# Gated linear attention two heads at a time, and all DeltaNet inputs beside the local attention

### Which function is being tuned?

```python
def hybrid_layer(x, ...):
    h = rmsnorm(x, mix_norm_g)
    proj = h @ w_in
    (gla_q, gla_k, gla_v, gla_r, gla_lr, att_q, att_k, att_v,
     gdn_q, gdn_k, gdn_v, gdn_z, gdn_a, gdn_b, merge) = split_columns(proj, IN_WIDTHS)
    o_gla = gla_mixer(gla_q, gla_k, gla_v, gla_r, gla_lr, gla_w_gate_up, gla_b_gate, gla_norm_g)
    o_att = chunk_band_attention(att_q, att_k, att_v, att_rel_bias)
    o_gdn = gated_deltanet(gdn_q, gdn_k, gdn_v, gdn_z, gdn_a, gdn_b, gdn_conv_w, gdn_a_log,
                           gdn_dt_bias, gdn_norm_g)
    gates = jax.nn.sigmoid(merge.astype(F32)).reshape(b, s, N_BRANCHES, D_MODEL)
    y = (gates[:, :, 0] * (o_gla @ w_branch_gla) + gates[:, :, 1] * (o_att @ w_branch_att)
         + gates[:, :, 2] * (o_gdn @ w_branch_gdn))
    x = x + y @ w_out
    ...

def gla_mixer(q, k, v, r, gate_lr, w_gate_up, b_gate, norm_g):      # 4 heads of 128, chunks of 64
    log_a = jax.nn.log_sigmoid(gate_lr @ w_gate_up + b_gate) / GLA_GATE_NORM
    gc = jnp.cumsum(to_chunks(log_a, GLA_HEADS), axis=3)
    def step(state, inp):
        q_, k_, v_, g_ = inp
        diff = jnp.where(causal[:, :, None], g_[:, :, :, None, :] - g_[:, :, None, :, :], -jnp.inf)
        scores = jnp.einsum('bhik,bhijk->bhij', q_, jnp.exp(diff) * k_[:, :, None, :, :])
        o = q_ * exp(g_) @ state + scores @ v_
        state = exp(g_last) * state + (k_ * exp(g_last - g_))^T @ v_
        return state, o
    ...
    return gated_head_rmsnorm(o, r, norm_g, GLA_HEADS)
```

### Which lines change?

The GLA gets two sets of its buffers and takes heads 0 and 1 in step, then heads 2 and 3 in step beside the outputs of 0 and 1, then the outputs of 2 and 3. The gate input gr2 is no longer produced alone but as the first part of the GLA's filler, and the DeltaNet tiles 0 to 7 leave that filler. All sixteen DeltaNet tiles are the filler of the local attention, with their scratch in `S[0..2]`. The GLA's output is written over its gate tiles (40 to 43) and read from there by the merge; DeltaNet tiles 12 to 15 move to buffers 16 to 19. The main loops have 56 steps before and 34 after for the GLA, and 32 for the attention in both.

```diff
-        self.GD = list(range(20, 28)) + list(range(36, 44))
+        self.GD = list(range(20, 28)) + list(range(36, 40)) + list(range(16, 20))
...
 def pe_block2
-        drain(self.pe_linear(e, "gr2", n_in, range(GR, GR + 4), U, um))
 
         def att_inputs():
+            yield from self.pe_linear(e, "gr2", n_in, range(GR, GR + 4), U, um, fine=True)
             yield from self.pe_linear(e, "aq", n_in, range(AQ, AQ + 4), U, um, fine=True)
             yield from self.pe_linear(e, "ak", n_in, range(AK, AK + 4), U, um, fine=True)
             yield from self.pe_token_major(e, "av", n_in, AV, U, um)
-        fill = itertools.chain(att_inputs(), self.pe_gdn_inputs(e, U, um, range(8), "S71"))
-        pump(self.pe_gla(e), fill, 0.85)
+        fill = att_inputs()
+        pump(self.pe_gla(e), fill, 1.0)
         drain(fill)
         self.pe_meet(e, "met1")
-        fill = self.pe_gdn_inputs(e, U, um, range(8, 16), "S1")
-        pump(self.pe_attention(e), fill, 0.8)
+        fill = self.pe_gdn_inputs(e, U, um, range(16))
+        pump(self.pe_attention(e), fill, 1.05)
         drain(fill)
         self.pe_meet(e, "met2")
-        fill = self.pe_merge(e, U, um, [(0, 16), (1, 28)])
+        fill = self.pe_merge(e, U, um, [(0, 40), (1, 28)])
...
+    def gla_sets(self):
+        t, S = self.t, self.S
+        return ([t(44), t(69), t(22), t(23)], [t(50), t(72), t(24), t(25)], [[t(46), t(47)], [t(16), t(17)]],
+                [[t(48), t(49)], [t(18), t(19)]], [[S[0], S[1]], [t(20), t(21)]])
...
 pe_gla
-                    last = e.matmul(pair(bank, p), pair(KE[i], p), pair(QE[i], p), start=True, stop=True)
+                    last = e.matmul(pair(bank, p), pair(KE[h % 2][i], p), pair(QE[h % 2][i], p), start=True, stop=True)
...
-                if li == 2 and h + 1 < HEADS:
-                    decay(h + 1)
+                if li == 1 + 2 * (h % 2) and h + 2 < HEADS:
+                    decay(h + 2)
...
         decay(0)
-        yield from scores(0)
-        for h in range(1, HEADS):
-            yield from in_step(scores(h), output(h - 1))
-        yield from output(HEADS - 1)
+        decay(1)
+        yield from in_step(scores(0), scores(1))
+        yield from in_step(scores(2), scores(3), itertools.chain(output(0), output(1)))
+        yield from output(2)
+        yield from output(3)
...
 dve_gla (front)
-            s, i, g = LEVELS[li], li % 2, G[h % 2]
+            s, g, x = LEVELS[li], G[h], E[h % 2][li % 2]
             if li >= 2:
                 e.wait_ge(*PE.at("gla_level", h, li - 2))
-            elif h:
-                e.wait_ge(*PE.at("gla_level", h - 1, li + 4))
+            elif h >= 2:
+                e.wait_ge(*PE.at("gla_level", h - 2, li + 4))
```

More of the change, by code:

```diff
@@ L606, in pe_meet, with pe_gdn_inputs @@
             e.wait_ge(*other.at(name))
-    def pe_gdn_inputs(self, e, U, um, tiles, square):
-        PE = self.PE
-        sq = {"S71": self.t(71), "S1": self.S[1]}[square]
+    def pe_gdn_inputs(self, e, U, um, tiles):
+        PE, sq = self.PE, self.S[1]
         def l2_norm(k):
@@ L656, in pe_gla @@
         Q, K, V = (lambda k, o=o: t(o + k) for o in (28, 32, 36))
-        QE, KE, SCORES = [t(48), t(49)], [S[0], S[1]], [t(50), t(72)]
+        _, SCORES, _, QE, KE = self.gla_sets()
         A1, KDT, QG, KDC = t(45), t(52), t(55), t(56)
@@ L710, in output @@
             for p in range(BLK):
-                e.matmul(pair(bank, p), pair(V(p), h), pair(SCORES[h % 2], p), start=True, stop=False)
+                e.matmul(pair(bank, p), pair(V(p), h), pair(SCORES[h], p), start=True, stop=False)
                 for c in (2 * p, 2 * p + 1):
@@ L1277, in act_block2 @@
         drain(self.act_token_major(e, "gv", lambda b: t(36 + b)))
-        drain(self.act_linear(e, "gr2", range(12, 16), lambda f: t(28 + f), ACT.Silu))
         def att_inputs():
+            yield from self.act_linear(e, "gr2", range(12, 16), lambda f: t(28 + f), ACT.Silu, fine=True)
             yield from self.act_linear(e, "aq", range(16, 20), lambda f: t(41 + f), ACT.Copy, fine=True)
@@ L1283, in att_inputs @@
             yield from self.act_token_major(e, "av", lambda b: t(65 + b))
-        fill = itertools.chain(att_inputs(), self.act_gdn_inputs(e, range(8), [t(70), t(71), t(70)]))
-        pump(self.act_gla(e), fill, 0.85)
+        fill = att_inputs()
+        pump(self.act_gla(e), fill, 1.0)
         drain(fill)
         self.act_meet(e, "met1")
-        fill = self.act_gdn_inputs(e, range(8, 16), [S[0], S[1], S[2]])
-        pump(self.act_attention(e), fill, 0.8)
+        fill = self.act_gdn_inputs(e, range(16), [S[0], S[1], S[2]])
+        pump(self.act_attention(e), fill, 1.05)
         drain(fill)
@@ L1393, in act_gla @@
         t, S, PE, AC, VE, GP = self.t, self.S, self.PE, self.AC, self.VE, self.GP
-        G, A1, E = [t(44), t(69)], t(45), [t(46), t(47)]
+        G, _, E, _, _ = self.gla_sets()
+        A1 = t(45)
         O, KDT, QG, KDC, A2 = t(51), t(52), t(55), t(56), S[3]
@@ L1406, in front @@
         def front(h, li):
-            i = li % 2
+            x = E[h % 2][li % 2]
             e.wait_ge(*VE.at("gla_diff", h, li))
-            AC.after(e).activation(E[i], E[i], ACT.Abs).then_inc(AC.sem, AC.mark())
-            AC.after(e).activation(E[i], E[i], ACT.Exp, scale=-1.0).then_inc(AC.sem, AC.mark("gla_e", h, li))
+            AC.after(e).activation(x, x, ACT.Abs).then_inc(AC.sem, AC.mark())
+            AC.after(e).activation(x, x, ACT.Exp, scale=-1.0).then_inc(AC.sem, AC.mark("gla_e", h, li))
         def scores(h):
@@ L1426, in output @@
                 e.wait_ge(*PE.at("gla_norm", h - 1))
-            AC.after(e).activation(QG, G[h % 2], ACT.Exp).then_inc(AC.sem, AC.mark("gla_qg", h))
+            AC.after(e).activation(QG, G[h], ACT.Exp).then_inc(AC.sem, AC.mark("gla_qg", h))
             e.wait_ge(*VE.at("gla_kdiff", h))
@@ L2031, in dve_block2 @@
         drain(self.dve_gdn_rows(e))
-        fill = itertools.chain(iter(range(8 + 8 + 9)), self.dve_gdn_inputs(e, range(8), [t(70), t(71), t(70)]))
-        pump(self.dve_gla(e), fill, 0.85)
-        drain(fill)
+        drain(self.dve_gla(e))
         self.dve_meet(e, "met1")
-        fill = self.dve_gdn_inputs(e, range(8, 16), [S[0], S[1], S[2]])
-        pump(self.dve_attention(e), fill, 0.8)
+        fill = self.dve_gdn_inputs(e, range(16), [S[0], S[1], S[2]])
+        pump(self.dve_attention(e), fill, 1.05)
         drain(fill)
@@ L2131, in dve_gla @@
         Q, K, R = (lambda k, o=o: t(o + k) for o in (28, 32, 40))
-        G, E, QE, SCORES = [t(44), t(69)], [t(46), t(47)], [t(48), t(49)], [t(50), t(72)]
+        G, SCORES, E, QE, _ = self.gla_sets()
         O, QG, KDC, TMP, A2 = t(51), t(55), t(56), S[2], S[3]
@@ L2137, in decay @@
         def decay(h):
-            g = G[h % 2]
+            g = G[h]
             e.wait_ge(*AC.at("gla_abs", h))
@@ L2152, in front @@
                 e.wait_ge(*PE.at("gla_level", h, li - 2))
-            elif h:
-                e.wait_ge(*PE.at("gla_level", h - 1, li + 4))
-            VE.after(e).tensor_tensor(E[i].rearrange("p (b s) -> p b s", s=2 * s), g3, ref, ALU.subtract).then_inc(
+            elif h >= 2:
+                e.wait_ge(*PE.at("gla_level", h - 2, li + 4))
+            VE.after(e).tensor_tensor(x.rearrange("p (b s) -> p b s", s=2 * s), g3, ref, ALU.subtract).then_inc(
                 VE.sem, VE.mark("gla_diff", h, li))
@@ L2159, in front @@
                 e.wait_ge(*AC.at("gq", h))
-            VE.after(e).tensor_tensor(QE[i], Q(h), E[i], ALU.mult).then_inc(VE.sem, VE.mark("gla_qe", h, li))
+            VE.after(e).tensor_tensor(QE[h % 2][li % 2], Q(h), x, ALU.mult).then_inc(VE.sem, VE.mark("gla_qe", h, li))
         def back(h, li):
@@ L2165, in back @@
                                       ALU.mult).then_inc(VE.sem, VE.mark(frees=("gla_level", h, li)))
-            VE.after(e).tensor_tensor(SCORES[h % 2], SCORES[h % 2], TMP, ALU.add).then_inc(
+            VE.after(e).tensor_tensor(SCORES[h], SCORES[h], TMP, ALU.add).then_inc(
                 VE.sem, VE.mark("gla_score", h, li))
@@ L2172, in scores @@
             e.wait_ge(*PE.at("gla_diag", h))
-            if h >= 2:
-                e.wait_ge(*PE.at("gla_o", h - 2))
-            VE.after(e).tensor_tensor(wide(SCORES[h % 2]), wide(self.bank("gla_diag", h)), self.masked("ident"),
+            VE.after(e).tensor_tensor(wide(SCORES[h]), wide(self.bank("gla_diag", h)), self.masked("ident"),
                                       ALU.mult).then_inc(VE.sem, VE.mark(frees=("gla_diag", h)))
@@ L2208, in output @@
             yield
-            self.dve_head_norm(e, "gla", h, O, R(h), t(16 + h), "gla_norm_g_2", KDC)
+            self.dve_head_norm(e, "gla", h, O, R(h), R(h), "gla_norm_g_2", KDC)
             yield
         decay(0)
[L2213 to L2216, removed]
+        decay(1)
+        yield from in_step(scores(0), scores(1))
+        yield from in_step(scores(2), scores(3), itertools.chain(output(0), output(1)))
+        yield from output(2)
```

(25 more changed lines are left out.)

### What does the profiler show before the change?

How to read it: one execution, slowest core, us unless ns; L and a number is a source line. 1 busy time by engine, 2 the same in 40 slices (tenths; PEclk the granted TensorE clock), 3 DMA queues, 4 the chain that set the end, 5 groups by cost and what they waited for, 6 DMA issues and landing times.

```text
span 4189.6 us, 40054 instructions
## 1 busy us (share of the span) xinstructions
PE 3663.3 (87%) x15604; PEld 2828.9 (68%) x15604; DVE 2116.6 (51%) x2801; ACT 1456.5 (35%) x1815; POOL 292.9 (7%) x152
## 2 busy tenths in 40 slices
PE   7999778898999886557998899997898888798998
PEld 5886666586887565444776578884686666586886
DVE  7556799644333345543333343334537677534443
ACT  2223226423222444434221232223435455323222
POOL 3000000000000343200221100000000000000000
PEclk9999899899999988767899899999999999898999
DMA  7553112122222111001111122221121111122222
GB/s 286 186 186 105 65 59 82 61 86 76 96 96 86 61 55 41 26 25 31 33 46 43 65 81 96 96 95 63 61 91 55 51 51 51 46 96 71 96 97 74
DMA packets 94110, 331.52 MB, mean 79 GB/s; under 512 B 10448, under 2 KB 11600, under 8 KB 93664
## 3 DMA queue, kind: packets, MB, share of 16 engines
q1 hardware_dynamic: 92336, 325.68, 23.1%
q10 hardware_dynamic: 1584, 3.28, 0.2%
HBM read 326.82 MB, written 2.10 MB: 79 GB/s over the span
## 4 chain that ended last, share of the span: by engine, by line
PE 66%; DVE 22%; ACT 8%; issue 2%; DMA 0%; POOL 0%; SPq 0%; DVEq 0%; ACTq 0%; POOLq 0%
PE bank L371 16%; PE bank L372 16%; PE bank L373 16%; DVE work L1885 7%; PE bank L416 3%; DVE weight_ring_low L1691 2%; PE bank L440 2%; PE bank L442 2%; PE bank L441 2%; PE bank L375 2%; PE bank L780 2%; DVE scratch L1789 2%; DVE work L2473 1%; ACT weight_ring_high L1042 1%; DVE work L1789 1%
## 5 line engine op out<-in xcount | busy, mean ns | idle before, releaser
L371 PE MATMUL bank<-work_split,weight_ring_high 128*128 128x512 f32 x3664 | 1503.8, 410 | 114.7 <-DVE weight_ring_low L1691 93.2
L372 PE MATMUL bank<-work_split,weight_ring_high 128*128 128x512 f32 x3664 | 1451.5, 396 | 0.0
L373 PE MATMUL bank<-work_split,weight_ring_low 128*128 128x512 f32 x3664 | 1448.5, 395 | 0.0
L371 PEld LDWEIGHTS bank<-work_split,weight_ring_high 128*128 128x128 f32 x3664 | 704.6, 192 | 331.8 <-issue 100.3
L1691 DVE TENSOR_TENSOR weight_ring_low<-weight_ring,weight_ring_high 128x1024 fp32r<-128x1024 f32 (+1 forms) x452 | 547.5, 1211 | 558.2 <-ACT weight_ring_high L1042 545.2
L372 PEld LDWEIGHTS bank<-work_split,weight_ring_high 128*128 128x128 f32 x3664 | 704.9, 192 | 154.7 <-issue 16.0
L373 PEld LDWEIGHTS bank<-work_split,weight_ring_low 128*128 128x128 f32 x3664 | 702.8, 192 | 151.7
L1042 ACT ACTIVATE weight_ring_high<-weight_ring 128x1024 fp32r<-128x1024 f32 (+1 forms) x528 | 554.7, 1051 | 678.3 <-PE bank L373 474.7
L1691 POOL TENSOR_TENSOR weight_ring_low<-weight_ring,weight_ring_high 128x1024 fp32r<-128x1024 f32 x76 | 189.0, 2487 | 968.6 <-ACT weight_ring_high L1042 584.2
L440 PE MATMUL bank<-work_split,weight_ring_high 128*128 128x512 f32 x448 | 180.9, 404 | 64.9 <-DVE work_split L1778 45.0
L1885 DVE SCALAR_TENSOR_TENSOR work<-work,vector_columns 128x511 f32<-128x511 f32 (+7 forms) x264 | 194.7, 737 | 9.3
(11 more groups left out here) (333 smaller groups left out, 3337.5 us busy)
## 6 DMA issues: line engine op xcount, KB each, us to landing
weight_ring<-weights SPq DMA_DIRECT2D x504, 512.0 KB, 3.2
work<-ada_w_T SPq DMA_DIRECT2D x72, 512.0 KB, 4.2
weight_ring<-weights SPq DMA_DIRECT2D x24, 384.0 KB, 3.0
weight_ring<-weights SPq DMA_DIRECT2D x24, 256.0 KB, 2.6
work<-x SPq DMA_DIRECT2D x4, 512.0 KB, 11.5
work<-rel_rows ACTq DMA_DIRECT2D x8, 256.0 KB, 2.7
out<-work SPq DMA_DIRECT2D x1, 2048.0 KB, 6.2
constant_columns<-constants SPq DMA_DIRECT2D x1, 1408.0 KB, 8.2
```

The lines of the kernel that those rows point to most:

```text
L371: e.matmul(bank, pair(w[0], at), x, start=first, stop=False)
L372: e.matmul(bank, pair(w[0], at), x_low, start=False, stop=False)
L373: last = e.matmul(bank, pair(w[1], at), x, start=False, stop=end)
```

### How fast was the old version?

| what | value |
|---|---|
| time, median of 3 | 4193.23 us (4191.51 to 4198.72) |
| profiled execution | 4191.44 us, span 4189.6 us, granted clock 0.929 |
| TensorE busy | 3663.3 us (87%) |
| VectorE busy | 2116.6 us (51%) |
| ScalarE busy | 1456.5 us (35%) |
| GpSimd busy | 292.9 us (7%) |
| chain that ended last | PE 66%, DVE 22%, ACT 8%, issue 2% |

### What was expected?

VectorE's in-order queue was taken to set the GLA's pace, no engine being full. GLA stage from 340 to about 200 us and gr2's 22 us gone, attention 80 us more: 4193 - 160 + 80 = 4113; predicted 4110 us, range 4065 to 4155.

### Faster or slower?

Change in run time: -0.81%.

| | before | after |
|---|---|---|
| time, median | 4192.37 us (4189.31 to 4198.72) | 4160.21 us (4157.63 to 4160.66) |
| ratio to before | | 0.9919, 95% interval 0.9907 to 0.993 |
| profiled span | 4189.6 us | 4158.8 us |
| granted clock | 0.929 | 0.933 |

The kernel became 32 us faster, where 83 us were forecast; 4160 us lies above the range. In the traces the stages can be cut at three matmuls that every version has: the first one of the GLA's decay (in the kernel before, the start of gr2), the first score of the local attention, and the first of the DeltaNet.

The account below looks back on a forecast made before the run.

Parts of the forecast that it names:

- Moving the tiles: GLA and attention stages: eight DeltaNet tiles leaving the GLA take roughly 100 us off VectorE there; attention pays 80 us more.
- The feared interlock of the two chains: Attention stage: norm and softmax chains hold each other up in in-order queues, stage 350 us, about 4200 us total; slower 0.05.
- gr2 in the filler: GLA stage: the 22 us in which gr2 ran alone vanish into the stage.
- Two heads in step: GLA stage: two heads together take 30 to 40 us off the decay and score waits only.

### Why was the prediction half right and the time wrong?

The GLA stage runs from the first decay matmul (in the kernel before, from the start of gr2) to the first score of the local attention, the attention stage from there to the first matmul of the DeltaNet.

**The cause of the outcome.** The kernel became 32 us faster and not 83, because taking the GLA heads two at a time, which was to save 40 us, cost about 13. The change is three changes. Each was measured by adding it to the ones before (ratios against the kernel before):

| step | ratio | GLA stage | attention stage |
|---|---|---|---|
| kernel before | 1 | 363.5 us | 182.7 us |
| gr2 into the GLA's filler | 0.9949 | 346.0 us | 182.5 us |
| and DeltaNet tiles 0 to 7 beside the attention | 0.9879 | 246.3 us | 257.6 us |
| and the heads two at a time (all of the change) | 0.9919 | 258.2 us | 259.3 us |

The 32 us come from the first two: about 21 us from no longer running gr2, the GLA's gate input, alone, and about 29 us from moving the tiles (27 us by the spans of the traces, 4172.3 and 4145.6). Taking the heads two at a time gives some 17 us of that back by the ratios, 13 us by the spans (4145.6 and 4158.8 us). The second step also brings the change's buffers and filler rates, which were not tried apart from the tiles.

**Moving the tiles: right in its size, and nearly in its parts.** The prediction took about 100 us of VectorE's queue out of the GLA stage (some 57 us of work and 45 us of waits) and put 80 us into the attention. Measured, the GLA stage lost 99.7 us (64 us of VectorE's busy time and 35 us of its idle time) and the attention gained 75.1. The attention stage, forecast at 265 us, took 259.3. The prediction laid all twelve reciprocals and the 52.0 us of waiting before them to the DeltaNet tiles. Four of the twelve are the GLA's own, and kept 24.5 us of the waiting when the tiles had gone; the sum counted eight of them, and what it had too large was the waits, 45 us for 35. In the attention the eight reciprocals of the tiles have 32.7 us of waiting before them, so their chain (square, matmul, root, reciprocal) did not get shorter there. What paid was the host's own idle time: VectorE's wait for TensorE's scores fell from 60.8 to 31.9 us as the tiles' work came into it. The feared interlock of the two chains, at 350 us, did not come.

**gr2 in the filler: right, a little too generous.** 22 us were counted, and the kernel with that alone was 21 us faster by its ratio. The GLA stage itself was 346 us and not 340, so gr2 costs some 6 us there. VectorE's same 220 instructions took 205.8 us in it and not 196.2; the 10 us more stand beside GpSimd's making of low weight parts, which for gr2 had run while VectorE was idle.

**Two heads in step: wrong in sign.** This is the step of the prediction that failed. It made the GLA stage 200 us and took 40 us (340 less 100 less 200) for the decay and score waits that two heads would fill. The stage took 258. Of the 58 us, 40 are this term, 12 the loss in its place, and 6 are gr2. The step failed for three reasons.

- A wait was counted twice. The 39.1 us before the decays were but for 0.6 us one gap, of 38.54 us, that ended at 1488.21, 2 us into the stage as the prediction cut it (from 1486); VectorE had waited there since 1449.7, while other products and then gr2 ran. Time that gr2 gave back was then counted once more as a wait of the GLA.
- The wait that was real could not be filled. VectorE issues difference, wait, product for one head and then the same for the other, in one queue; the other head's difference stands behind the first head's wait. With heads one after another it waited 48.0 us for exponentials, with two in step 42.0. When both differences were put ahead of both waits, 16.6 us were left, and the stage went from 258.2 to 244.6 us. The prediction said that VectorE "still stands between each difference and its exponential", and took 30 to 40 us off all the same.
- VectorE's operations became longer. The same 172 instructions took 140.9 us with heads one after another and 153.1 with two in step, at the same idle time of 105 us (141.4 and 153.7 us up to the exact ends of the stage); these 12 us are the whole loss of the stage. They are time beside GpSimd, which does two things here: it multiplies k by the exponential, and it makes the low parts of weights. Two pieces of the kernel after's timeline, VectorE and GpSimd, show the second (start, duration):

```profile
1591.43 0.69 DVE L2170 TENSOR_TENSOR scratch<-bank,constant_columns 128x512 f32<-128x512 f32 x1
1592.15 2.57 DVE L2172 TENSOR_TENSOR work<-work,scratch 128x512 f32<-128x512 f32 x1
...
1589.06 1.72 POOL L2642 TENSOR_TENSOR work<-work 128x512 f32<-128x512 f32 x1 [2.00 <-ACT work L1417]
1591.81 2.37 POOL L1699 TENSOR_TENSOR weight_ring_low<-weight_ring,weight_ring_high 128x1024 fp32r<-128x1024 f32 x1 [1.03 <-ACT weight_ring_high L1048]
```

VectorE's sum of the scores, 0.69 us when undisturbed, begins at 1592.15, inside a GpSimd weight operation that ends at 1594.18, and ends at 1594.72, 0.54 us behind it, as if it had done nothing until GpSimd was nearly through. All nine sums of 1.95 us or more end 0.54 to 0.56 us behind such an operation. In the kernel after the sums took 0.69 to 2.85 us and the differences 0.69 to 2.59. The mask, which reads PSUM and one constant tile, took 691 to 694 ns all 24 times. The Trainium skill says the same on its page "SBUF — State Buffer", section "SBUF: two separate sides": VectorE and GpSimd share a pair of ports under an exclusive lock, which a VectorE operation with two SBUF inputs has to take against a GpSimd operation that reads SBUF. This case's trace agrees, with 2.57 us for 0.69.

The products of k come in by what stands behind VectorE's own product with q, since one exponential releases both. First the kernel after, then the version with the heads one after another:

```profile
1599.57 0.69 DVE L2166 TENSOR_TENSOR work<-work 128x512 f32<-128x512 f32 x1 [1.36 <-ACT work L1417]
1600.29 1.63 DVE L2161 TENSOR_TENSOR work<-work 128x512 f32<-128x512 f32 x1
1599.66 1.72 POOL L2642 TENSOR_TENSOR scratch<-work 128x512 f32<-128x512 f32 x1 [5.49 <-ACT work L1417]
...
1527.24 0.69 DVE L2164 TENSOR_TENSOR work<-work 128x512 f32<-128x512 f32 x1 [2.64 <-ACT work L1416]
1528.04 0.69 DVE L2168 TENSOR_TENSOR scratch<-bank,constant_columns 128x512 f32<-128x512 f32 x1
1528.76 0.86 DVE L2170 TENSOR_TENSOR work<-work,scratch 128x512 f32<-128x512 f32 x1
```

With two in step the other head's difference follows (L2161, both inputs in SBUF) and takes 1.63 us, to 0.54 us behind GpSimd's product of k. One after another the mask of the same head follows (L2168, one input in PSUM), is not held up, and lets most of GpSimd's product go by. Counted over the whole stage, as the time of each VectorE instruction over the shortest of its line, by what GpSimd did beside it:

| | GLA stage | VectorE busy | over the shortest, beside products of k | beside weight parts | beside both |
|---|---|---|---|---|---|
| one after another | 246.3 us | 141.4 us | 3.8 us | 16.8 us | 1.6 us |
| two in step (the kernel after) | 258.2 us | 153.7 us | 11.7 us | 20.9 us | 2.0 us |
| one after another, without the products | 242.9 us | 142.2 us | | 22.9 us | |
| two in step, without the products | 246.0 us | 143.4 us | | 24.2 us | |

So 8 of the 12 us lie beside the products of k and 4 beside the weight parts. The total of the differences hides this (28.9 and 28.5 us): with two in step they met the products and, one excepted, no longer the weight parts, which the sums met in their place (23.8 and 32.9 us). That the products made most of the loss was tried: leaving them out took 12 us off the stage with two in step and 3 us with the heads one after another, and the gap between the two orders shrank from 12 us to 3.

**What stays open.** With both differences ahead of both waits and GpSimd's products of k left out the stage was 238 us, and VectorE was still idle about 93 us of it. Which of the waits for norms, decays and states ends that stage was not separated. The version with the heads one after another also spreads the filler over 56 steps instead of 34 and makes the decays at other places, so the 12 us are the price of the whole reordering. The 4 us of it beside the weight parts may well be these placements: two scalings in the decays of heads 2 and 3 took 2.4 us each beside a weight part, where all four took 0.43 us with the heads one after another. Of the 3 us that remain between the orders without the products, 1 us is VectorE's busy time and the rest is not explained.

### What carries over to other kernels?

Before pricing "two independent chains side by side", write down the order in the one queue of the engine that waits: if each chain's wait stands between its own issue and its own use, the second chain fills little of it (here 48.0 us of waiting became 42.0) until both issues are moved ahead of both waits (16.6 us). Look too at which operation comes to stand beside the other engine's work: here the order alone changed VectorE's busy time by 12 us. An idle time in a group is booked to the instruction that ends it, also when it began before the window; look up the single gaps with their start before counting them, or the wait at the entry of a stage is counted twice. A filler is worth moving if the stage that it leaves loses more time than the new host, with waits of its own to fill, gains: here 100 us against 75.

### What did the runs show of the hardware?

VectorE's fp32 operations on two SBUF tiles (128x512) took 0.69 us alone and up to 2.85 us beside GpSimd, which itself took 1.7 us for a product of that size and 2.5 us for 128x1024. Scaling one SBUF tile took 0.43 us alone and 2.4 us beside GpSimd. With one operand in PSUM they kept to 0.69 us: in the kernel after's stage 18 of these ran beside a GpSimd operation for over 0.3 us, and none took longer. Moving the same VectorE and GpSimd work into another order changed VectorE's busy time by 12 us of 141, so busy time is not a constant of the work where the two overlap. Removing GpSimd's products with the heads one after another did not help VectorE (141.4 us over the whole stage, and 142.2 without), since its sums then met GpSimd's weight operations more often: 11 of 24 did for 19 us over the shortest, where it had been 4 for 5 us.
